# The RG-LRU stage of a hybrid decoder layer, staged over two channel chunks at a time instead of four

## The chip, the cores and the metric

The kernel runs on the 8 cores of one Trainium2 chip. Four sequences of 4,096 tokens are split in halves, one half for each core. There is no exchange between cores: a core that holds a second half also runs the recurrent stage over the first half of its sequence, to have the state at its start, and a core that holds a first half runs the same program on zeros. The metric is the device time of the slowest core, in microseconds (us).

## The reference, cut to what matters

```python
h = rmsnorm(x, norm_mix_g) * (1.0 + sc1) + sh1
x_rnn, y_rnn, u_pool, g_a, g_b = split(h @ w_in)
xr = causal_conv(x_rnn, conv_w, conv_b)                  # 4 taps along the tokens
r = sigmoid(block_diag(xr, w_rg_a) + b_rg_a)             # blocks of 256 channels
i = sigmoid(block_diag(xr, w_rg_x) + b_rg_x)
log_a = -8.0 * r * softplus(a_param)
a = exp(log_a);  mult = sqrt(-expm1(2.0 * log_a))        # mult = 1 for the first token
hr[t] = a[t] * hr[t-1] + (xr * i * mult)[t]              # a scan over the tokens
branch_a = (gelu(y_rnn) * hr) @ w_branch_a
branch_b = pool_branch(u_pool) @ w_branch_b
x = x + gt1 * ((sigmoid(g_a) * branch_a + sigmoid(g_b) * branch_b) @ w_out)
x = x + gt2 * (relu(norm2(x) @ w_up) ** 2 @ w_down)
return rmsnorm(x, final_g)
```

The model width is 1,024 and the sequence 4,096; the change touches only the lines from `x_rnn` to `gelu(y_rnn) * hr`.

## The kernel before, in words

The program is written for five queues (TensorE or PE, ScalarE or ACT, VectorE or DVE, GpSimd or POOL, and SP, which issues the DMAs). A small recorder (`S.op`, `S.dma`) puts each instruction at the end of its engine's queue in the order in which the Python runs, and derives the semaphore waits from the names of the buffers that an instruction reads and writes. An engine works through its queue strictly in that order, so the order of the Python calls is the schedule.

The recurrent stage has channels on the partitions and tokens along the free axis. The 1,024 channels are 8 chunks of 128; the tokens are 8 tiles `T` of 512. Tiles 0 to 3 (the first half, "history") only advance the recurrent state; tiles 4 to 7 ("main") also give the product `prodA`. Two neighbouring chunks are one block of the gate weights. The work buffers (`xs`, `xr`, `xrb`, `thr`, `thi`, `a2`, `t1`) have four places, `i` = 0 to 3, one for each chunk of a pass. A pass before covers four chunks and has three parts:

- `s12` projects a chunk (8 matmuls, L384), ACT copies the result into `xs` and scales it into `xr` (L388, L390), DVE adds the other three taps of the convolution (L394, three instructions a chunk) and casts to `xrb` (L397). POOL keeps the last three tokens in `xh` (L392).
- `s34` forms both gates from `xrb` (L414, two matmuls each; both chunks of a block are needed), ACT takes tanh into `thr` and `thi` (L417) and then exp in place in `thr` (L422), POOL squares it into `a2` (L424), DVE forms `t1` (L426).
- `s56` takes the square root of `a2` on ACT (L435), multiplies `t1` by it on POOL (L442), scans on DVE (L446) and saves the last state in `hst` on POOL (L451). In main tiles it also projects `y` (L460), takes gelu on ACT into `thi` (L463) and multiplies on POOL into `prodA` (L465). In tiles 0 and 4 DVE first corrects the first token of `a2` (L438, L440), ahead of POOL's multiply.

The main loop over passes `n` calls `s34(n)`, `s12(n+1)`, `s56(n)`. Between them stand, once in a token tile, the norm of the next tile (`norm_part1`, on ACT, L344 to L350, and `norm_part2`: 32 transposes on PE, L360, with 8 evictions by DVE, L363). `tick()` puts one step of a weight stream into the queues: a DMA of a 128-row strip into one of two staging buffers, and the cast of the strip before it on ACT (L240). The last `s12` starts streams of 8 strips into slots 3 and 0; slot 3 is the memory of `xs`, so the first of these casts waits until the last convolution has read `xs`. A stream of 8 more strips and a barrier end the stage; the pooling branch comes after it (its first DVE instruction is L563).

Of the kernel before, what the change touches and what calls it, by code (L numbers as in the profile page):

```python
# [135 lines left out]
def build_nc():  # L136
# [31 lines left out]
    with ExitStack() as st:  # L168
# [206 lines left out]

        def s12(T, sb2, hview, hkeys, last=False):
            for i in range(4):
                c = 4 * sb2 + i
                b = nb()
# [22 lines left out]

        def s34(T, sb2):
            for i in range(4):
                c = 4 * sb2 + i
                bl, j = i // 2, i % 2
                blk = 2 * sb2 + bl
                for (wg, dst, hb, dk) in ((wa_g, thr, DV_HBA, "thr"), (wi_g, thi, DV_HBX, "thi")):
                    b = nb()

                    def mmgate(e, j=j, b=b, wg=wg, blk=blk, bl=bl):
                        ins = None
                        for jj in range(2):
# [6 lines left out]
            for i in range(4):  # L420
                c = 4 * sb2 + i
                S.op("act", lambda e, i=i, c=c: e.activation(out=thr[:, i, :], in_=thr[:, i, :], func=AF.Exp, scale=DV(DV_M4, c), bias=DV(DV_M4, c)),  # L422
# [5 lines left out]

        def s56(T, sb2, hview, hkeys):
            main = T >= 4  # L430
            mt = T - 4
            m0 = mt * TT
            for i in range(4):
                c = 4 * sb2 + i
                S.op("act", lambda e, i=i: e.activation(out=a2[:, i, :], in_=a2[:, i, :], func=AF.Sqrt, scale=-0.25, bias=0.25),  # L435
# [3 lines left out]
                elif T == 4:  # L439
# [3 lines left out]
                     reads=[f"t1{i}", f"a2{i}"], writes=[f"t1{i}"])  # L443
            for i in range(4):
                c = 4 * sb2 + i
# [3 lines left out]
            for i in range(4):  # L449
                c = 4 * sb2 + i  # L450
                S.op("pool", lambda e, i=i, c=c: e.tensor_copy(out=hst[:, c:c + 1], in_=a2[:, i, TT - 1:TT]), reads=[f"a2{i}"], writes=[f"hst{c}"])  # L451
            if main:
                for i in range(4):
                    c = 4 * sb2 + i
                    b = nb()
# [19 lines left out]
        norm_part2(d0, k0)  # L475
        seq = [(T, sb2) for T in range(8) for sb2 in range(2)]
        s12(0, 0, d0, k0)
        for n, (T, sb2) in enumerate(seq):
            dst_fn, dkeys = hT_view(T)
            if (T, sb2) == (3, 0):  # L480
                S.op("pool", lambda e: e.tensor_copy(out=hTh[:], in_=hT_st[1][:, :, TT - 16:TT]), reads=dkeys, writes=["hTh"])
            if sb2 == 1 and T + 1 < 8:
                dn_, kn_ = hT_view(T + 1)
                norm_part2(dn_, kn_)
            s34(T, sb2)
            if n < 6:
                tick(2)
            if n == 6:
                flush()
                load_small(wpl, "S2c", w_pl)  # L490
            if sb2 == 0 and T + 1 < 8:
                norm_part1()
                if T + 2 < 8:
                    norm_load(T + 2)
            if n + 1 < len(seq):
                T2, sbn = seq[n + 1]
                dn, kn = hT_view(T2)
                if sbn == 0:
                    if T2 == 4:
                        S.op("dve", lambda e: e.tensor_scalar(out=xh[:], in0=xh[:], scalar1=FM, scalar2=None, op0=ALU.mult),  # L500
                             reads=[f"xh{c}" for c in range(8)] + ["vecs"], writes=[f"xh{c}" for c in range(8)])
# [400 lines left out]
```

How the kernel before makes its waits and increments, by code:

```python
            def body(e):  # L111
                for waits, fn, inc in self.q[engname]:
                    for sk, val in waits:
                        e.wait_ge(sems[sk], val)
                    if fn is not None:
                        ins = fn(e)
                        if inc is not None:
                            ins.then_inc(sems[inc[0]], inc[1])
```

## Time and profile before

| what | value |
|---|---|
| two executions, us | 1870.01 and 1986.82 (median 1928.42) |
| the profiled execution, us | 1873.9 |
| its span on the slowest core, us | 1872.4 (cores from 1855.8) |
| PE busy | 1189.5 us, 64% |
| DVE busy | 800.5 us, 43% |
| ACT busy | 740.4 us, 40% |
| POOL busy | 347.5 us, 19% |

The profiled execution agrees with the faster of the two executions. Busy shares are means over the whole span. The recurrent stage lies between about 95 and 745 us; in it no engine is busy for much more than 60% of the time, while PE is at 80% from there to the end.

### The profile page before, as it was taken

Reading aid. Unit: us, or ns where it says so; the run is one execution under the profiler, and the core shown is the slowest. Engines: PE = TensorE matmul, PEld = TensorE weight load, DVE = VectorE, ACT = ScalarE, POOL = GpSimd, SP = SyncE. Lnnn points to the kernel's source line nnn. Section 1 sums busy time; section 2 is a strip of 40 time slices with the busy share of each in tenths; the row PEclk is TensorE's granted clock in tenths of the full one; section 3 lists DMA queues with packets and bytes.
Section 4 is the critical chain, followed back from the end, with each engine's and each line's share of the span. In section 5 each row is a group of like instructions: output and inputs, shape, how many; then the busy total and the mean of one; then the engine's idle time right before and its main releaser. Section 6 shows DMA issues by size and latency. Waiting matters only on the chain.

```text
span 1872.4 us, 17521 instructions; the slowest of 8 cores (1855.8 to 1872.4 us)
## 1 busy us (share of the span) xinstructions
PE 1189.5 (64%) x5152; PEld 520.3 (28%) x5152; DVE 800.5 (43%) x1122; ACT 740.4 (40%) x1100; POOL 347.5 (19%) x389
## 2 busy tenths in 40 slices
PE   0235343365554731586675749767699999989993
PEld 0111121122222310132232324333344344434441
DVE  4057558657576641433334133544432122122115
ACT  2365674576646663011111411103543433433334
POOL 0015344344464551100101012310000000000000
PEclk9966576687776865798897879878799999999997
DMA  7520201101100035000000643436220121230004
GB/s 239 186 73 23 68 22 58 45 1 46 68 0 1 1 91 178 0 1 1 0 1 13 212 158 113 168 113 206 95 93 1 34 89 57 59 111 12 1 0 180
DMA packets 37534, 131.86 MB, mean 70 GB/s; under 512 B 3008, under 2 KB 6336, under 8 KB 37440
## 3 DMA queue, kind: packets, MB, share of 16 engines
q1 hardware_dynamic: 37440, 130.74, 20.9%
q8 instruction: 43, 0.70, 0.1%
q14 instruction: 51, 0.42, 0.1%
HBM read 122.34 MB, written 8.39 MB: 70 GB/s over the span
## 4 chain that ended last, share of the span: by engine, by line
PE 38%; DVE 19%; DMA 15%; ACT 13%; issue 11%; POOL 3%; SPq 1%; DVEq 1%; ACTq 0%; POOLq 0%
PE ps L802 12%; PE ps L788 10%; DVE xr L394 6%; PE ps L550 4%; DVE a L446 3%; DMA gtb<-w_in 3%; DMA gtb<-w_up 3%; PE ps L601 3%; PE ps L610 2%; POOL t L442 2%; ACT slot L240 2%; ACT thr L422 2%; DMA wTs<-w_adaT 2%; DMA gtb<-w_o 2%; DVE sa L563 2%
## 5 line engine op out<-in xcount | busy, mean ns | idle before, releaser
L802 PE MATMUL ps<-slot,ff 128*128 128x512 bf16 x1024 | 232.0, 389 | 33.3 <-ACT ff L792 33.3
L806 DVE TENSOR_TENSOR x<-ps,x 128x512 f32<-128x512 f32 x128 | 88.5, 692 | 346.5 <-PE ps L802 346.5
L788 PE MATMUL ps<-h2T,slot 128*128 128x512 bf16 x1024 | 223.6, 379 | 1.3 <-DVE h2T L728 1.3
L394 DVE SCALAR_TENSOR_TENSOR xr<-xs,vecs,xr 128x512 f32<-128x512 f32 x192 | 164.1, 855 | 131.2 <-ACT xr L390 112.3
L414 PE MATMUL ps<-xrb,wa_g 128*128 128x512 bf16 x128 | 59.6, 564 | 200.2 <-DVE hT_all L363 55.0
L791 ACT ACTIVATE rr<-ps 128x512 f32<-128x512 f32 x128 | 76.1, 595 | 266.8 <-PE ps L788 266.4
L802 PEld LDWEIGHTS ps<-slot,ff 128*128 128x128 bf16 x1024 | 101.1, 100 | 164.3 <-issue 51.9
L788 PEld LDWEIGHTS ps<-h2T,slot 128*128 128x128 bf16 x1024 | 100.1, 98 | 122.2 <-issue 1.5
L240 ACT ACTIVATE slot<-gtb 128x1024 bf16<-128x1024 f32 x72 | 76.0, 1056 | 114.4 <-DMA gtb<-w_up 52.8
L360 PE MATMUL ps<-ident,xn 128*128 128x128 bf16 x256 | 32.9, 305 | 134.1 <-ACT xn L350 95.2
L446 DVE TENSOR_TENSOR_SCAN a<-thr,hst,t 128x512 f32<-128x512 f32 x64 | 103.7, 1678 | 23.5 <-POOL t L442 18.2
L442 POOL TENSOR_TENSOR t<-t,a 128x512 f32<-128x512 f32 x64 | 105.0, 1670 | 24.9 <-ACT a L435 12.8
L584 PE MATMUL ps<-pmb,wpl 128*128 128x512 bf16 x64 | 29.4, 613 | 102.2 <-DVE pmb L569 69.8
L792 ACT ACTIVATE ff<-rr 128x512 bf16<-128x512 f32 x128 | 80.6, 630 | 11.8
L384 PE MATMUL ps<-hT_st,slot 128*128 128x512 bf16 x256 | 60.6, 398 | 30.7 <-ACT slot L219 27.3
L424 POOL TENSOR_TENSOR a<-thr 128x512 f32<-128x512 f32 x64 | 64.5, 1039 | 76.0 <-ACT thr L422 76.0
L414 PEld LDWEIGHTS ps<-xrb,wa_g 128*128 128x128 bf16 x128 | 14.0, 123 | 230.6 <-issue 228.7
L550 PE MATMUL ps<-hT_all,slot 128*128 128x512 bf16 x256 | 77.5, 470 | 0.0
L554 ACT ACTIVATE us<-ps 128x512 f32<-128x512 f32 x32 | 19.1, 597 | 142.6 <-PE ps L550 140.6
L679 POOL TENSOR_TENSOR mB<-tt,mB 128x512 bf16<-128x512 f32 x32 | 41.6, 1313 | 180.3 <-DVE tt L677 113.4
L665 PE MATMUL ps<-hT_all,slot 128*128 128x512 bf16 x256 | 64.7, 398 | 13.7 <-ACT slot L240 13.7
L392 POOL COPY xh<-xs 128x3 f32<-128x3 f32 x64 | 14.7, 230 | 313.5 <-ACT xs L388 164.1
(128 smaller groups left out, 1880.3 us busy)
## 6 DMA issues: line engine op xcount, KB each, us to landing
xt<-xin SPq DMA_DIRECT2D x12, 2048.0 KB, 9.9
gtb<-w_in SPq DMA_DIRECT2D x40, 512.0 KB, 4.2
wTb<-w_adaT SPq DMA_DIRECT2D x8, 2048.0 KB, 7.9
gtb<-w_up SPq DMA_DIRECT2D x24, 512.0 KB, 3.7
stgE<-w_dn SPq DMA_DIRECT2D x24, 512.0 KB, 4.1
wTs<-w_adaT SPq DMA_DIRECT2D x4, 2048.0 KB, 27.3
yout<-x SPq DMA_DIRECT2D x16, 512.0 KB, 4.1
gtb<-w_b SPq DMA_DIRECT2D x8, 512.0 KB, 4.4
```

The lines of the kernel that those rows point to most:

```text
L240: S.op("act", lambda e: e.activation(out=slot_t[:, kc, :], in_=st_t[:], func=AF.Identity), reads=[st_k], writes=[key] + list(extra))
L394: S.op("dve", lambda e, i=i, c=c, k=k: e.scalar_tensor_tensor(out=xr[:, i, :], in0=xs[:, i, k:k + TT], scalar=V(V_CW0 + k, c), in1=xr[:, i ...
L414: ins = e.matmul(ps[b][:, :], lhsT=wg[:, 2 * blk + jj, j * P:(j + 1) * P], rhs=xrb[:, 2 * bl + jj, :], start=(jj == 0), stop=(jj == 1))
L442: S.op("pool", lambda e, i=i: e.tensor_tensor(out=t1[:, i, :], in0=t1[:, i, :], in1=a2[:, i, :], op=ALU.mult), reads=[f"t1{i}", f"a2{i}"], ...
L446: S.op("dve", lambda e, i=i, c=c: e.tensor_tensor_scan(out=a2[:, i, :], data0=thr[:, i, :], data1=t1[:, i, :], initial=hst[:, c:c + 1], op ...
L550: ins = e.matmul(ps[b][:, :], lhsT=slots[3][:, k, c * P:(c + 1) * P], rhs=hT_all[:, k, m0:m0 + TT], start=(k == 0), stop=(k == 7))
L665: ins = e.matmul(ps[b][:, :], lhsT=slots[3][:, k, c * P:(c + 1) * P], rhs=hT_all[:, k, m0:m0 + TT], start=(k == 0), stop=(k == 7))
L788: ins = e.matmul(ps[b][:, :], lhsT=slots[us_][:, k, j * P:(j + 1) * P], rhs=h2T[:, k, m0:m0 + TT], start=(k == 0), stop=(k == 7))
L791: S.op("act", lambda e, b=b, i2=i2: e.activation(out=rr[i2][:], in_=ps[b][:, :], func=AF.Relu), reads=[f"ps{b}"], writes=[f"rr{i2}"])
L792: S.op("act", lambda e, j=j, i2=i2, fb=fb: e.activation(out=fb[:, j, :], in_=rr[i2][:], func=AF.Square), reads=[f"rr{i2}"], writes=[f"{fk} ...
L802: ins = e.matmul(ps[b][:, :], lhsT=fb[:, j, s * P:(s + 1) * P], rhs=slots[ds_][:, j, half * 512:(half + 1) * 512], start=(j == 0), stop=(j ...
L806: S.op("dve", lambda e, s=s, half=half, b=b, mt=mt: e.tensor_tensor(out=x1[:, mt * 4 + s, half * 512:(half + 1) * 512], in0=ps[b][:, :], i ...
```

## The change

Passes cover one block of two chunks instead of two blocks of four chunks; there are 32 passes `n = (T, blk)` instead of 16. The place of a chunk is `i = 2 * (blk % 2) + jj_`, so neighbouring passes use different places of the same buffers. The instructions on data are the same in number and size. `norm_part1` now follows the gates of block 0 of a tile, `norm_part2` precedes those of block 2. The ticks of the weight streams are spread anew: one in each of the first 12 passes (before: two in each of the first 6), and four at each of four places in the last two passes (before: three).

```diff
-        def s12(T, sb2, hview, hkeys, last=False):
-            for i in range(4):
-                c = 4 * sb2 + i
+        def s12(T, blk, hview, hkeys, last=False):
+            for jj_ in range(2):
+                i = 2 * (blk % 2) + jj_
+                c = 2 * blk + jj_
...
-        def s34(T, sb2):
-            for i in range(4):
-                c = 4 * sb2 + i
-                bl, j = i // 2, i % 2
-                blk = 2 * sb2 + bl
+        def s34(T, blk):
+            for jj_ in range(2):
+                i = 2 * (blk % 2) + jj_
+                c = 2 * blk + jj_
+                bl, j = blk % 2, jj_
...
-        seq = [(T, sb2) for T in range(8) for sb2 in range(2)]
+        seq = [(T, blk) for T in range(8) for blk in range(4)]
...
-            if sb2 == 1 and T + 1 < 8:
+            if blk == 2 and T + 1 < 8:
                 dn_, kn_ = hT_view(T + 1)
                 norm_part2(dn_, kn_)
-            s34(T, sb2)
-            if n < 6:
-                tick(2)
-            if n == 6:
+            s34(T, blk)
+            if n < 12:
+                tick(1)
+            if n == 12:
                 flush()
                 load_small(wpl, "S2c", w_pl)
-            if sb2 == 0 and T + 1 < 8:
+            if blk == 0 and T + 1 < 8:
                 norm_part1()
...
-                s12(T2, sbn, dn, kn, last=(n + 1 == len(seq) - 1))
-            if n >= 14:
-                tick(3)
-            s56(T, sb2, dst_fn, dkeys)
-            if n >= 14:
-                tick(3)
+                s12(T2, b2, dn, kn, last=(n + 1 == len(seq) - 1))
+            if n >= 30:
+                tick(4)
+            s56(T, blk, dst_fn, dkeys)
+            if n >= 30:
+                tick(4)
```

All loops of `s34` and `s56` are cut in the same way. The lines below `s12` move down by one to six in the new program (L414 becomes L415, L442 becomes L445, and so on).

ACT's queue in tile 3, from the last tanh and the exps (L422) of one pass over the `xs` and `xr` evictions of the next (L388, L390) to its square roots and the first tanh after them. Before:

```order
L417 ACTIVATE thi_81<-ps,dv_44 128x512
L422 ACTIVATE thr_80<-thr_80,dv_44 128x512 x4
L388 ACTIVATE xs_84<-ps 128x512
L390 ACTIVATE xr_79<-ps,vecs_43 128x512
L388 ACTIVATE xs_84<-ps 128x512
L390 ACTIVATE xr_79<-ps,vecs_43 128x512
L388 ACTIVATE xs_84<-ps 128x512
L390 ACTIVATE xr_79<-ps,vecs_43 128x512
L388 ACTIVATE xs_84<-ps 128x512
L390 ACTIVATE xr_79<-ps,vecs_43 128x512
L435 ACTIVATE a_40_82<-a_40_82 128x512 x4
L417 ACTIVATE thr_80<-ps,dv_44 128x512
```

Now, at the same place:

```order
L424 ACTIVATE thr_80<-thr_80,dv_44 128x512 x2
L389 ACTIVATE xs_84<-ps 128x512
L391 ACTIVATE xr_79<-ps,vecs_43 128x512
L389 ACTIVATE xs_84<-ps 128x512
L391 ACTIVATE xr_79<-ps,vecs_43 128x512
L438 ACTIVATE a_40_82<-a_40_82 128x512 x2
L418 ACTIVATE thr_80<-ps,dv_44 128x512
L418 ACTIVATE thi_81<-ps,dv_44 128x512
L418 ACTIVATE thr_80<-ps,dv_44 128x512
L418 ACTIVATE thi_81<-ps,dv_44 128x512
L424 ACTIVATE thr_80<-thr_80,dv_44 128x512 x2
L389 ACTIVATE xs_84<-ps 128x512
```

The same kinds of instruction follow each other in the same cycle, at half the length: the evictions for the next pass still stand behind the tanhs and exps of this one.

DVE's queue in the third tile, where the transposed norm is evicted (L363): the cast of the last chunk of a pass, the scans (L446, listed by its general name), the evictions, `t1`, and the convolution of the next pass. Before:

```order
L397 CAST xrb_85<-xr_79 128x512
L446 SCALAR_TENSOR_TENSOR a_40_82<-thr_80,hst_49,t_41_83 128x512 x4
L363 TENSOR_SCALAR hT_st_35_77<-ps,dv_44 128x512 x8
L426 SCALAR_TENSOR_TENSOR t_41_83<-thi_81,xr_79 128x512 x4
L387 COPY xs_84<-xh_47 128x3
L394 SCALAR_TENSOR_TENSOR xr_79<-xs_84,vecs_43,xr_79 128x512 x3
L397 CAST xrb_85<-xr_79 128x512
L387 COPY xs_84<-xh_47 128x3
L394 SCALAR_TENSOR_TENSOR xr_79<-xs_84,vecs_43,xr_79 128x512 x3
L397 CAST xrb_85<-xr_79 128x512
```

Now:

```order
L398 CAST xrb_85<-xr_79 128x512
L450 SCALAR_TENSOR_TENSOR a_40_82<-thr_80,hst_49,t_41_83 128x512 x2
L363 TENSOR_SCALAR hT_st_35_77<-ps,dv_44 128x512 x8
L428 SCALAR_TENSOR_TENSOR t_41_83<-thi_81,xr_79 128x512 x2
L388 COPY xs_84<-xh_47 128x3
L395 SCALAR_TENSOR_TENSOR xr_79<-xs_84,vecs_43,xr_79 128x512 x3
L398 CAST xrb_85<-xr_79 128x512
L388 COPY xs_84<-xh_47 128x3
L395 SCALAR_TENSOR_TENSOR xr_79<-xs_84,vecs_43,xr_79 128x512 x3
L398 CAST xrb_85<-xr_79 128x512
L450 SCALAR_TENSOR_TENSOR a_40_82<-thr_80,hst_49,t_41_83 128x512 x2
```

Two scans instead of four stand between the cast and the evictions, and the next scans come after two chunks of convolution.

POOL's queue in a main tile: squares (L424), `xh` copies (L392), the multiply of `t1` (L442), states (L451), `prodA` (L465). Before:

```order
L424 TENSOR_TENSOR a_40_82<-thr_80 128x512 x4
L392 COPY xh_47<-xs_84 128x3 x4
L442 TENSOR_TENSOR t_41_83<-t_41_83,a_40_82 128x512 x4
L451 COPY hst_49<-a_40_82 128x1 x4
L465 TENSOR_TENSOR prodA_75<-thi_81,a_40_82 128x512 x4
L424 TENSOR_TENSOR a_40_82<-thr_80 128x512 x4
L392 COPY xh_47<-xs_84 128x3 x4
L442 TENSOR_TENSOR t_41_83<-t_41_83,a_40_82 128x512 x4
```

Now:

```order
L426 TENSOR_TENSOR a_40_82<-thr_80 128x512 x2
L393 COPY xh_47<-xs_84 128x3 x2
L445 TENSOR_TENSOR t_41_83<-t_41_83,a_40_82 128x512 x2
L456 COPY hst_49<-a_40_82 128x1 x2
L471 TENSOR_TENSOR prodA_75<-thi_81,a_40_82 128x512 x2
L426 TENSOR_TENSOR a_40_82<-thr_80 128x512 x2
L393 COPY xh_47<-xs_84 128x3 x2
L445 TENSOR_TENSOR t_41_83<-t_41_83,a_40_82 128x512 x2
L456 COPY hst_49<-a_40_82 128x1 x2
L471 TENSOR_TENSOR prodA_75<-thi_81,a_40_82 128x512 x2
L426 TENSOR_TENSOR a_40_82<-thr_80 128x512 x2
L393 COPY xh_47<-xs_84 128x3 x2
```

The multiplies of `t1` stand behind the second `xh` copy of a pass, where they stood behind the fourth.

## Rows read from the trace of the kernel before

**Rows 1.** Timeline, DVE: last cast of passes 0, 8, 14 and 15.

```profile
107.14 0.43 DVE L397 CAST xrb<-xr 128x512 bf16<-128x512 f32 x1
...
398.67 1.30 DVE L397 CAST xrb<-xr 128x512 bf16<-128x512 f32 x1
...
629.77 1.30 DVE L397 CAST xrb<-xr 128x512 bf16<-128x512 f32 x1
...
662.08 0.43 DVE L397 CAST xrb<-xr 128x512 bf16<-128x512 f32 x1
```

**Rows 2.** Timeline of tile 2 (start us, us, instruction, [idle before <-releaser]), PE and ACT.

```profile
264.90 1.09 ACT L240 ACTIVATE slot<-gtb 128x1024 bf16<-128x1024 f32 x1
265.84 1.08 ACT L344 ACTIVATE xn<-xt 128x1024 bf16<-128x1024 f32 x1
...
276.34 0.57 ACT L388 ACTIVATE xs<-ps 128x512 f32<-128x512 f32 x1
...
299.24 1.01 PE L414 MATMUL ps<-xrb,wa_g 128*128 128x512 bf16 x2 [17.47 <-DVE hT_st L363]
...
300.39 1.28 ACT L417 ACT_TABLE_LOAD   x1 [17.27 <-PE ps L414]
...
301.68 0.69 ACT L417 ACTIVATE thr<-ps,dv 128x512 f32<-128x512 f32 x1
...
306.26 2.96 ACT L422 ACTIVATE thr<-thr,dv 128x512 f32<-128x512 f32 x4
...
309.08 0.63 ACT L388 ACTIVATE xs<-ps 128x512 f32<-128x512 f32 x1
```

**Rows 3.** Timeline of tile 2, DVE and POOL: a convolution and what follows it.

```profile
263.14 4.03 POOL L424 TENSOR_TENSOR a<-thr 128x512 f32<-128x512 f32 x4 [2.26 <-ACT thr L422]
...
277.76 2.48 DVE L394 SCALAR_TENSOR_TENSOR xr<-xs,vecs,xr 128x512 f32<-128x512 f32 x3 [5.63 <-ACT xr L390]
...
280.40 0.43 DVE L397 CAST xrb<-xr 128x512 bf16<-128x512 f32 x1 [0.17 <-DVE xr L394]
...
287.44 4.09 DVE L394 SCALAR_TENSOR_TENSOR xr<-xs,vecs,xr 128x512 f32<-128x512 f32 x3
...
287.60 6.45 POOL L442 TENSOR_TENSOR t<-t,a 128x512 f32<-128x512 f32 x4
291.63 1.30 DVE L397 CAST xrb<-xr 128x512 bf16<-128x512 f32 x1
292.85 5.81 DVE L446 TENSOR_TENSOR_SCAN a<-thr,hst,t 128x512 f32<-128x512 f32 x4
...
298.58 3.68 DVE L363 TENSOR_SCALAR hT_st<-ps,dv 128x512 bf16<-128x512 bf16 x8
```

**Rows 4.** Timeline, DVE: scans of tile 0, second pass.

```profile
177.97 7.59 DVE L446 TENSOR_TENSOR_SCAN a<-thr,hst,t 128x512 f32<-128x512 f32 x4 [1.53 <-POOL t L442]
```

**Rows 5.** Timeline of main tile 5: gates, tanh, exp; then a cast and its gate.

```profile
525.17 1.01 PE L414 MATMUL ps<-xrb,wa_g 128*128 128x512 bf16 x2 [12.36 <-DVE hT_all L363]
...
528.62 0.68 ACT L417 ACTIVATE thi<-ps,dv 128x512 f32<-128x512 f32 x1
...
531.63 1.28 ACT L422 ACT_TABLE_LOAD   x1
...
543.59 0.43 DVE L397 CAST xrb<-xr 128x512 bf16<-128x512 f32 x1
...
544.27 0.59 PE L414 MATMUL ps<-xrb,wa_g 128*128 128x512 bf16 x2 [0.40 <-DVE xs L387]
```

**Rows 6.** Waits from 101 to 745 us: total us, times, longest us.

```profile
ACT L417 <- DVE a L446: 32.2, 3, 11.3
...
ACT thr L417 <- DVE a L446: 23.5, 4, 7.9
...
ACT thi L417 <- POOL prodA L465: 17.5, 9, 6.3
```

**Rows 7.** Timeline, DVE, end of the stage: first pooling instruction.

```profile
745.07 1.26 DVE L563 TENSOR_TENSOR sa<-us 128x1054 f32<-128x1054 f32 x1 [11.50 <-ACT us L554]
```

More of the change, by code:

```diff
@@ L419, in s34 @@
                          reads=[f"ps{b}", "dvhba", "dvhbx"], writes=[f"{dk}{i}"])
-            for i in range(4):
-                c = 4 * sb2 + i
+            for jj_ in range(2):
+                i = 2 * (blk % 2) + jj_
+                c = 2 * blk + jj_
                 S.op("act", lambda e, i=i, c=c: e.activation(out=thr[:, i, :], in_=thr[:, i, :], func=AF.Exp, scale=DV(DV_M4, c), bias=DV(DV_M4, c)),
@@ L427, in s34, with s56 @@
                      reads=[f"thi{i}", f"xr{i}"], writes=[f"t1{i}"])
-        def s56(T, sb2, hview, hkeys):
+        def s56(T, blk, hview, hkeys):
             main = T >= 4
@@ L432, in s56 @@
             m0 = mt * TT
-            for i in range(4):
-                c = 4 * sb2 + i
+            for jj_ in range(2):
+                i = 2 * (blk % 2) + jj_
+                c = 2 * blk + jj_
                 S.op("act", lambda e, i=i: e.activation(out=a2[:, i, :], in_=a2[:, i, :], func=AF.Sqrt, scale=-0.25, bias=0.25),
@@ L443, in s56 @@
                      reads=[f"t1{i}", f"a2{i}"], writes=[f"t1{i}"])
-            for i in range(4):
-                c = 4 * sb2 + i
+            for jj_ in range(2):
+                i = 2 * (blk % 2) + jj_
+                c = 2 * blk + jj_
                 S.op("dve", lambda e, i=i, c=c: e.tensor_tensor_scan(out=a2[:, i, :], data0=thr[:, i, :], data1=t1[:, i, :], initial=hst[:, c:c + 1],
@@ L448, in s56 @@
                      reads=[f"thr{i}", f"t1{i}", f"hst{c}", f"a2{i}"], writes=[f"a2{i}"])
-            for i in range(4):
-                c = 4 * sb2 + i
+            for jj_ in range(2):
+                i = 2 * (blk % 2) + jj_
+                c = 2 * blk + jj_
                 S.op("pool", lambda e, i=i, c=c: e.tensor_copy(out=hst[:, c:c + 1], in_=a2[:, i, TT - 1:TT]), reads=[f"a2{i}"], writes=[f"hst{c}"])
             if main:
-                for i in range(4):
-                    c = 4 * sb2 + i
+                for jj_ in range(2):
+                    i = 2 * (blk % 2) + jj_
+                    c = 2 * blk + jj_
                     b = nb()
@@ L475, in build_nc @@
         norm_part2(d0, k0)
-        seq = [(T, sb2) for T in range(8) for sb2 in range(2)]
+        seq = [(T, blk) for T in range(8) for blk in range(4)]
         s12(0, 0, d0, k0)
-        for n, (T, sb2) in enumerate(seq):
+        for n, (T, blk) in enumerate(seq):
             dst_fn, dkeys = hT_view(T)
-            if (T, sb2) == (3, 0):
+            if (T, blk) == (3, 0):
                 S.op("pool", lambda e: e.tensor_copy(out=hTh[:], in_=hT_st[1][:, :, TT - 16:TT]), reads=dkeys, writes=["hTh"])
-            if sb2 == 1 and T + 1 < 8:
+            if blk == 2 and T + 1 < 8:
                 dn_, kn_ = hT_view(T + 1)
                 norm_part2(dn_, kn_)
-            s34(T, sb2)
-            if n < 6:
-                tick(2)
-            if n == 6:
+            s34(T, blk)
+            if n < 12:
+                tick(1)
+            if n == 12:
                 flush()
                 load_small(wpl, "S2c", w_pl)
-            if sb2 == 0 and T + 1 < 8:
+            if blk == 0 and T + 1 < 8:
                 norm_part1()
@@ L495, in build_nc @@
             if n + 1 < len(seq):
-                T2, sbn = seq[n + 1]
+                T2, b2 = seq[n + 1]
                 dn, kn = hT_view(T2)
[L498 to L501, printed above, removed]
-                s12(T2, sbn, dn, kn, last=(n + 1 == len(seq) - 1))
-            if n >= 14:
-                tick(3)
-            s56(T, sb2, dst_fn, dkeys)
-            if n >= 14:
-                tick(3)
-            if (T, sb2) == (3, 1):
+                if b2 == 0 and T2 == 4:
+                    S.op("dve", lambda e: e.tensor_scalar(out=xh[:], in0=xh[:], scalar1=FM, scalar2=None, op0=ALU.mult),
+                         reads=[f"xh{c}" for c in range(8)] + ["vecs"], writes=[f"xh{c}" for c in range(8)])
+                s12(T2, b2, dn, kn, last=(n + 1 == len(seq) - 1))
[4 more added lines that the diff above has]
+                tick(4)
+            if (T, blk) == (3, 3):
                 S.op("dve", lambda e: e.tensor_scalar(out=hst[:], in0=hst[:], scalar1=FM, scalar2=None, op0=ALU.mult),
```

## The prediction, made before the changed kernel was run

> **What bounds the kernel now.** I read the share of each engine first, then the chain that ended last, then the timeline of the recurrent stage engine by engine. No engine fills that stage, so its length is a chain of waits, and the timeline shows which. Take the moment at which DVE has cast the last chunk of a pass. PE then runs the gates, ACT loads the tanh table and runs tanh and exp, and only then, because its queue is in order, the evictions that feed the next convolution; DVE convolves four chunks, casts, and the circle closes [rows 2, 3]. DVE idles in ACT's part and ACT in DVE's part. The four casts in [rows 1] measure it: from the end of the convolution of pass 0 (107.14 + 0.43 = 107.57 us) to that of pass 8 (399.97), the history tiles 0 to 3 take 292.4 us; to that of pass 14 (631.07), tiles 4 to 6 take 231.1; the last step to pass 15 (662.51) takes 31.4. Together 554.9 us. Then follow the weight strips and, at 745.07, the pooling branch [rows 7]. The change moves only these stretches.
>
> **One turn of the circle with two chunks.** No buffer makes the next pair's evictions wait, but they still stand behind this pair's tanh and exp on ACT, so the turn stays serial. From the end of a cast: 0.25 us to the gate (543.59 + 0.43 to 544.27) [rows 5]; 1.15 from the gate to ACT's start and 1.29 for the table load (299.24 to 300.39 to 301.68); tanh goes at 0.57 (eight from 301.68 to 306.26), four make 2.28; exp at 0.71 (four from 306.26 to 309.08), two make 1.42; from the first eviction to the convolution 1.42 (276.34 to 277.76) [rows 2, 3]. Sum 7.81 us.
>
> Convolution: one chunk every 3.23 us undisturbed (277.76 to 287.44 is three chunks). The last chunk of a pass is slower, because POOL starts to multiply `t1` as soon as the last `xh` copy lets it: three taps take 4.09 instead of 2.48 and the cast 1.30 instead of 0.43, under four multiplies in 6.45, 1.61 each [rows 3]. Before, this hit one chunk in four; now it hits one in two, but with two multiplies only. They start 0.16 after the taps and last 3.22, so until 3.38; at the disturbed speed (2.48/4.09 = 0.61) about 2.05 of 2.48 us of taps are done by then, the rest ends at 3.81, and with a gap of 0.1 and a cast of 0.43 the chunk takes 4.34, against 2.64 + 0.43 = 3.07 undisturbed (277.76 to 280.40, and the cast). A history pair costs 7.81 + 3.23 + 4.34 = **15.4 us**, or 14.1 where POOL comes too late to disturb: in tiles 0 and 4 its multiply waits for DVE's fix of the first token, behind the casts.
>
> In main tiles gelu leaves a table that serves tanh, so no load precedes it, but the exp needs one (531.63). The fourth tanh starts 3.45 after the first gate (525.17 to 528.62) [rows 5], since the gates run at the lower clock level: two matmuls take 1.01, against 0.59 at the upper level right after other work (544.27). I keep the lower, because PE will idle some 6 us in each turn. The lead is 0.25 + 3.45 + 0.57 + 0.15 + 1.29 + 1.42 + 1.42 = 8.55, the pair **16.1**, undisturbed 14.85.
>
> Once a tile: the norm lies on ACT between exp and eviction, 10.5 us as before (265.84 to 276.34) [rows 2]. At block 2 the gates wait for PSUM banks that the transposed norm holds until DVE has evicted it, and DVE scans first. Four scans took 5.73 (292.85 to 298.58), and the gate came 0.66 after them [rows 2, 3]; two scans make 2.9, so the gate comes at 3.5 instead of 0.25: 3.3 us, where the four cost 6. In tiles 0 and 4 the scans start 1.6 after the cast (the 1.53 of idle time in [rows 4]) and two take 3.8, so 5.8 us. A strip's cast costs 0.94 (264.90 to 265.84).
>
> **The sum.** Tile 0: 4 x 14.1 + 10.5 + 5.8 + three casts 2.8 = 75.5. Tile 1: 4 x 15.4 + 10.5 + 3.3 + four casts 3.8 = 79.2. Tile 2: 75.4 + 0.9 = 76.3. Tile 3, with the two casts of `wpl`: 77.3. History: 308.3 against 292.4, +15.9. Tile 4: 4 x 14.85 + 10.5 + 5.8 = 75.7; tiles 5 and 6: 4 x 16.1 + 13.8 = 78.2 each. Together 232.1 against 231.1, +1.0. Tile 7 up to its last convolution: 2 x 16.1 + 14.85 = 47.1 against 31.4 (its last pair is undisturbed, because ACT waits for a strip there), +15.7; but the first convolution is two chunks shorter, so everything starts 6.4 earlier. Net before the tail: +26.2 us.
>
> Where it goes: history pays for twice as many gate latencies, table loads and eviction leads (4 x 4.1 us a tile instead of 2 x 4.1) and gets back half of the scans ahead of the evictions. Main gets back as well what tanh waited for `prodA` to free `thi` (17.5 us) [rows 6], since neighbouring pairs now use other places, and about breaks even.
>
> **Moved and free edits.** The tail runs from the last convolution (662.51) to the first pooling instruction (745.07), 82.6 us, and is paced by 24 strips through two buffers. Less other work of ACT lies among the strips now (two pairs of `s56` and one of `s34`, about 15 us instead of 22), but more strips stand ahead of the barrier, so PE's first pooling matmuls start later against the last strip [rows 7]; I take -2, between -10 and +3. The strips of the `y` weights are all in by pass 8 and are needed from pass 16. SP's load of the next tile of `x` follows the norm as before. The fixes, state copies and `xh` copies keep their number, on POOL and DVE in times in which these wait for ACT; without that cover a 0.2 us copy each. POOL has about 10 us of work in a turn of 16. The square-root and gelu loads, twice as many, fall while DVE convolves; ACT is then done about 14.5 us into a main turn, and if it were later the next tanh would pay.
>
> Forecast: 1873.9 + 26.2 - 2 = **1898 us**, +1.3%. The sum stands against the profiled execution; the median of the two runs (1928.42) lies between it and an execution over 100 us longer, so I measure changes from 1873.9.
>
> **A rule against the change.** The trace prices a switch of ACT's table at 1.28 us of load, with the first tanh 1.30 after its start. The change adds one such load on the circle for every second pair, 16 in all, 20.5 us of the sum above. The Trainium skill, "ScalarE: Activation LUTs", section "Table sets: the hidden batching unit", says to do all calls of one set before going to another, which speaks against shorter passes; its section "What ACT_TABLE_LOAD costs" adds a drain of 1.38 us to each load. By that figure, as an estimate, the 16 loads would cost 22 us more and the time would be 1920; the trace shows no such drain beside the load, so the sum goes without it.
>
> **Rivals.** *The waits go and nothing replaces them.* The waits of ACT for the scans (32.2 + 23.5) and for `prodA` (17.5) are 73.2 us [rows 6], and the new places end them. If the added leads hid behind other work, the time would be 1873.9 - 73.2 = 1801. For it speaks that no engine is full. Against it: the waits for scans are long (up to 11.3) because they contain the convolution that ACT would wait for anyway; the gate's own result comes at most 1 to 2 us before the first scan ends. It would need the next pair's evictions ahead of this pair's tanh, and the order shows them behind. 6%.
>
> *DVE stands still while POOL multiplies.* If the second chunk of a pair pays for the two multiplies in full, at the 1.01 us that POOL needs alone (263.14: four in 4.03) [rows 3], that is 2.02 instead of 1.27 in each of the 22 disturbed pairs: +16.5, 1915. If it pays what the last of four chunks paid, cast included (1.61 + 0.87 = 2.48), +26.6, 1925. It decides the sign by the 2% bound from 1.9 us a pair on. For it: both orders start POOL's multiply with the last chunk. Against it: half as many multiplies are queued, and in [rows 3] the two engines together did more than one after the other would. 22%.
> The Trainium skill, "SBUF — State Buffer", section "Who interferes with whom", calls the port pair that DVE and GpSimd share an exclusive lock, which is the case of 1915. The trace does not agree fully: under that rule three taps among 2.5 multiplies would need 5.0 us, and took 4.09.
>
> **Chances.** A measurement of this kernel tells about 2% (1836 to 1911) from no change. Forecast 72%, from 1875 (gates at the upper clock level: 0.42 less in 16 history turns and 1.1 less in 15 main ones, -23; or no disturbance at all, 22 x -1.27 = -28) to 1911. Rival of the shared port 22%, up to 1925. Rival of the vanished waits 6%. Cutting off the latter and a little above, the range is 1870 to 1926. Faster by over 2%: 6%; within 2%: 70%; slower: 24%.
>
> **What would show it.** Right: the cast ends of successive pairs 15 to 16.5 us apart; ACT idle before each first tanh, released by PE and no more by DVE's scan or POOL; four loads of the tanh table in a history tile; taps at 0.82 in the first chunk of a pair and slower in the second. Wrong: pairs at 13 us or less (a part of the circle overlaps that I hold serial), a first tap that waits for DVE's own scans, or gates that run at the upper level.

## The result, and the profile after

The changed kernel takes 1903.56 us (median of 9 executions, 1897.86 to 1999.79) against 1874.68 us for the kernel before, run beside it (6 executions). The ratio is **1.0153, interval 1.0131 to 1.0175**: the change makes the kernel slower by about 29 us. The medians contain some executions in which one die was disturbed; every ratio here leaves those out.

The page of the changed kernel, span and busy times:

```profile
span 1902.0 us, 17281 instructions; the slowest of 8 cores (1885.7 to 1902.0 us)
...
PE 1178.1 (62%) x5054; PEld 517.3 (27%) x5152; DVE 801.6 (42%) x1122; ACT 798.1 (42%) x1140; POOL 338.0 (18%) x389
```

The span grew by 29.6 us (1872.4 before). ACT's busy time grew by 57.7 us (740.4 before), the only engine with clearly more of it; the others agree with before to 12 us. So no engine became the bound, and the answer must again be looked for in the chain of waits. First the two moments that bracket it: the last cast of the last pass, and the first pooling instruction (the rows that answer to [rows 1, 7]).

```profile
695.18 0.43 DVE L398 CAST xrb<-xr 128x512 bf16<-128x512 f32 x1
...
776.33 1.26 DVE L568 TENSOR_TENSOR sa<-us 128x1054 f32<-128x1054 f32 x1 [5.15 <-ACT us L559]
```

The last convolution ends at 695.61 instead of 662.51 (+33.1), the tail after it takes 80.7 instead of 82.6, and pooling starts 31.3 later. The whole loss therefore lies in the recurrent stage. Now one turn of the circle in a history tile, timeline of tile 2, to be read against [rows 2, 3], with the four engines in order of time:

```profile
282.47 0.43 DVE L398 CAST xrb<-xr 128x512 bf16<-128x512 f32 x1
...
283.15 1.01 PE L415 MATMUL ps<-xrb,wa_g 128*128 128x512 bf16 x2 [18.83 <-DVE xrb L398]
...
284.24 1.28 ACT L418 ACT_TABLE_LOAD   x1 [7.21 <-PE ps L415]
...
285.54 0.69 ACT L418 ACTIVATE thr<-ps,dv 128x512 f32<-128x512 f32 x1
...
287.83 1.53 ACT L424 ACTIVATE thr<-thr,dv 128x512 f32<-128x512 f32 x2
289.24 0.61 ACT L389 ACTIVATE xs<-ps 128x512 f32<-128x512 f32 x1
...
290.70 2.47 DVE L395 SCALAR_TENSOR_TENSOR xr<-xs,vecs,xr 128x512 f32<-128x512 f32 x3 [1.86 <-ACT xr L391]
...
293.95 4.09 DVE L395 SCALAR_TENSOR_TENSOR xr<-xs,vecs,xr 128x512 f32<-128x512 f32 x3
294.12 3.38 POOL L445 TENSOR_TENSOR t<-t,a 128x512 f32<-128x512 f32 x2
298.14 0.43 DVE L398 CAST xrb<-xr 128x512 bf16<-128x512 f32 x1
298.49 2.45 DVE L450 TENSOR_TENSOR_SCAN a<-thr,hst,t 128x512 f32<-128x512 f32 x2
```

From cast end to cast end (282.90 to 298.57) this is 15.67 us for two chunks. Everything follows everything else: ACT had stood still for 7.21 us until the gate released it, DVE for 1.86 us until the eviction did, and while DVE runs its taps ACT has only the square roots. The circle has the same stations as before; it is run 32 times instead of 16, and its first half (cast to first tap, 7.8 us) does not get shorter by half when the number of chunks does.

Waits from 101 to 780 us (total us, times, longest us), against [rows 6] and, for the gates, these two rows of the kernel before (101 to 745 us):

```profile
ACT L417 <- PE ps L414: 84.8, 6, 18.2
...
ACT thr L417 <- PE ps L414: 46.0, 5, 15.0
```

Now:

```profile
ACT L418 <- PE ps L415: 87.8, 13, 9.3
...
ACT thr L418 <- PE ps L415: 61.2, 28, 8.4
...
ACT L418 <- DVE a L450: 15.9, 3, 5.7
```

The waits of tanh for `prodA` (17.5 before) are gone, those for the scans fell from 55.7 to 15.9. The waits for the gates are 18 us longer, in 41 waits instead of 11. In sum ACT waits less than before, and is busy for 412.3 us of the stage instead of 340.9; most of the difference are table loads, 75 instead of 34. That is an account of ACT's time and not yet a cause. ACT's groups in the stage, first to last cast (busy us, mean ns | idle ahead):

```profile
L438 ACT ACT_TABLE_LOAD x23 | 29.5, 1283 | 0.4
L418 ACT ACT_TABLE_LOAD x17 | 21.8, 1283 | 110.2 <-PE ps L415 87.8 <-DVE a L450 15.9 <-remote 6.4
L469 ACT ACT_TABLE_LOAD x14 | 18.0, 1283 | 0.2
L424 ACT ACT_TABLE_LOAD x14 | 18.0, 1283 | 0.2
```

The loads for the square roots (L438) and gelu (L469) stand behind the evictions, in time in which DVE convolves; those for tanh (L418) and exp (L424) stand on the circle, 31 instead of 14. What they are worth there, an experiment below decides. A turn in a main tile (tile 6), against [rows 5]:

```profile
566.67 0.43 DVE L398 CAST xrb<-xr 128x512 bf16<-128x512 f32 x1
...
567.36 1.01 PE L415 MATMUL ps<-xrb,wa_g 128*128 128x512 bf16 x2 [5.47 <-DVE xrb L398]
...
568.46 0.69 ACT L418 ACTIVATE thr<-ps,dv 128x512 f32<-128x512 f32 x1 [3.41 <-PE ps L415]
569.32 0.69 ACT L418 ACTIVATE thi<-ps,dv 128x512 f32<-128x512 f32 x1 [0.17 <-PE ps L415]
...
571.02 0.69 ACT L418 ACTIVATE thi<-ps,dv 128x512 f32<-128x512 f32 x1 [0.17 <-PE ps L415]
571.73 1.28 ACT L424 ACT_TABLE_LOAD   x1
```

The four tanhs come 0.85 apart (568.46 to 571.02), each after a short wait for PE, because two gate matmuls take 1.01 us there: the lower of TensorE's two clock levels (1.2 GHz; the granted clock from 567.36 to 571.02 is 0.50), after 5.47 us of idle time. Main pairs take 16.64.

### The profile page after: what moved, and what is told of

Its sections match the earlier page's. It is cut to its first block, busy times and chain, and to the rows that moved or that the text cites. A ratio compares the mean times of both kernels' runs of the same rounds, so it can differ in the third digit from the quotient of the medians.

```text
span 1902.0 us, 17281 instructions; the slowest of 8 cores (1885.7 to 1902.0 us)
## 1 busy us (share of the span) xinstructions
PE 1178.1 (62%) x5054; PEld 517.3 (27%) x5152; DVE 801.6 (42%) x1122; ACT 798.1 (42%) x1140; POOL 338.0 (18%) x389
## 4 chain that ended last, share of the span: by engine, by line
PE 37%; DVE 19%; ACT 16%; DMA 15%; issue 9%; DVEq 1%; SPq 1%; another core or an unknown queue 0%; ACTq 0%; POOL 0%; POOLq 0%
PE ps L807 11%; PE ps L793 10%; DVE xr L395 9%; PE ps L555 4%; PE ps L415 3%; DMA gtb<-w_in 3%; DMA gtb<-w_up 3%; PE ps L606 2%; PE ps L615 2%; ACT thr L424 2%; ACT slot L240 2%; DVE junkf L292 2%; DMA wTs<-w_adaT 2%; DVE sa L568 2%; ACT xn L344 2%
## 5 line engine op out<-in xcount | busy, mean ns | idle before, releaser
L415 PE MATMUL ps<-xrb,wa_g 128*128 128x512 bf16 x122 | 63.9, 622 | 306.3 <-DVE xrb L398 194.9
L807 PE MATMUL ps<-slot,ff 128*128 128x512 bf16 x1003 | 227.9, 386 | 34.9 <-ACT ff L797 33.9
L395 DVE SCALAR_TENSOR_TENSOR xr<-xs,vecs,xr 128x512 f32<-128x512 f32 x192 | 182.9, 953 | 151.4 <-ACT xr L391 131.5
L445 POOL TENSOR_TENSOR t<-t,a 128x512 f32<-128x512 f32 x64 | 98.6, 1560 | 42.4 <-ACT a L438 18.1
L415 PEld LDWEIGHTS ps<-xrb,wa_g 128*128 128x128 bf16 x128 | 13.9, 127 | 334.7 <-issue 334.7
L450 DVE TENSOR_TENSOR_SCAN a<-thr,hst,t 128x512 f32<-128x512 f32 x64 | 86.7, 1396 | 33.6 <-POOL t L445 33.6
L385 PE MATMUL ps<-hT_st,slot 128*128 128x512 bf16 x256 | 68.2, 426 | 28.1 <-ACT slot L219 28.1
L428 DVE SCALAR_TENSOR_TENSOR t<-thi,xr 128x512 f32<-128x512 f32 x64 | 55.4, 873 | 45.4 <-ACT thi L418 45.2
L670 PE MATMUL ps<-hT_all,slot 128*128 128x512 bf16 x250 | 64.3, 399 | 13.9 <-ACT slot L240 13.4
L679 PE MATMUL ps<-prodA,slot 128*128 128x512 bf16 x252 | 63.6, 395 | 14.0 <-DVE tt L682 13.9
```

Of the source, the lines that this page charges most:

```text
L385: ins = e.matmul(ps[b][:, :], lhsT=slots[0][:, k, c * P:(c + 1) * P], rhs=hview(k), start=(k == 0), stop=(k == 7))
L395: S.op("dve", lambda e, i=i, c=c, k=k: e.scalar_tensor_tensor(out=xr[:, i, :], in0=xs[:, i, k:k + TT], scalar=V(V_CW0 + k, c), in1=xr[:, i ...
L445: S.op("pool", lambda e, i=i: e.tensor_tensor(out=t1[:, i, :], in0=t1[:, i, :], in1=a2[:, i, :], op=ALU.mult), reads=[f"t1{i}", f"a2{i}"], ...
L807: ins = e.matmul(ps[b][:, :], lhsT=fb[:, j, s * P:(s + 1) * P], rhs=slots[ds_][:, j, half * 512:(half + 1) * 512], start=(j == 0), stop=(j ...
```

## The experiments

Each ratio is to the kernel before, run beside it. Times of passes are differences between the ends of the last casts of successive passes.

**Is it the port that DVE and POOL share?** The rival that I gave 22%. POOL's multiply of `t1` is left out of both kernels:

```diff
-                S.op("pool", ... tensor_tensor(out=t1[:, i, :], in0=t1[:, i, :], in1=a2[:, i, :], op=ALU.mult) ...)
```

before_nomult: 

> The kernel before, with POOL's multiply of t1 by a2 left out (the scan takes t1 as DVE left it). Theory (a serial circle, paid once per pass): the disturbed last chunk of 10 passes gets 2.5 us shorter (-25), scans in tiles 0 and 4 need not wait for POOL (-9), prodA comes earlier in main tiles (-12): about 1829 us. Rival (the shared port between DVE and POOL makes the change slower): the same here, but see the sister run.

after_nomult: 

> The changed kernel, with POOL's multiply of t1 by a2 left out. Theory: 22 disturbed second chunks get 1.55 us shorter (-34) and the late scans of tiles 0 and 4 go (-6): about 1863 us, and it stays some 30 us behind the kernel before without that multiply, as the two are 28 apart with it. Rival (shared port): with the multiply gone the two kernels come within 8 us of each other.

Measured: 1826.14 us (ratio 0.9744, 0.9723 to 0.9765) and 1857.52 us (0.9914, 0.9897 to 0.9931). Both get faster by 46 to 48 us, so the multiply costs much, but in sum it costs both kernels the same: the distance between them is 31 us without it and 29 us with it. The multiply as a whole is not what makes the change slower. The chunks under it do cost the changed kernel more (22 of them 1.62 us each, 36 us, against 10 of 2.50, 25 us); what else hangs on the multiply, by difference, cost the kernel before more. Without the multiply a history pair is at 14.04 and a plain main pair at 15.02, the undisturbed 14.1 and 14.85 of the forecast.

**Are the additional table loads the price?** Square root becomes identity and gelu becomes tanh in the recurrent stage, so that both need no other table:

```diff
-AF.Sqrt
+AF.Identity
-AF.Gelu_apprx_tanh
+AF.Tanh
```

before_onetable: 

> The kernel before, with identity in place of the square root of a2 and tanh in place of gelu, so that only the norm still switches ACT's table in the recurrent stage. Theory: one table load a tile leaves the circle (8 x 1.29 = -10): about 1864 us. Rival (table loads are hidden, the loss is all gate and eviction latency): 1874.

after_onetable: 

> The changed kernel with the same two functions replaced. Theory: three table loads a tile leave the circle (24 x 1.29 = -31): about 1871 us, so that the distance to the kernel before with one table shrinks from 28 to about 7 us. Rival (table loads are hidden): 1902, and the distance stays 28.

Measured: 1857.49 us (0.9907, 0.9884 to 0.993) and 1883.25 us (1.0044, 1.0021 to 1.0067). Here I missed. The distance should have fallen from 29 us to 7 and fell to 26. The stage from the first cast to the last shows what the loads themselves bring: the changed kernel's goes from 593.9 to 576.3 (-17.6), that of before from 554.9 to 543.3 (-11.6). So the additional loads explain 6 us of the stage, not 20. ACT's timeline of the changed kernel with one table shows why, a turn that still has a load (after the norm) and one that has none:

```profile
285.01 1.28 ACT L418 ACT_TABLE_LOAD   x1 [7.21 <-PE ps L415]
...
288.60 1.53 ACT L424 ACTIVATE thr<-thr,dv 128x512 f32<-128x512 f32 x2
...
303.52 0.69 ACT L418 ACTIVATE thr<-ps,dv 128x512 f32<-128x512 f32 x1 [9.41 <-PE ps L415]
...
305.23 0.69 ACT L418 ACTIVATE thr<-ps,dv 128x512 f32<-128x512 f32 x1 [0.22 <-PE ps L415]
...
306.61 1.51 ACT L424 ACTIVATE thr<-thr,dv 128x512 f32<-128x512 f32 x2
```

With the load, exp comes 3.59 after ACT's start (285.01 to 288.60), without it 3.09 (303.52 to 306.61). Of a load of 1.28 us only 0.5 is gained, because PE delivers the gates in the meantime: without the load each tanh waits for the next gate. The load hides behind gates at the lower clock level. In plain main turns the way from cast to first tap got 1.3 to 1.6 shorter (8.77 to between 7.2 and 7.5), but the pairs fell by only 0.9 (16.64 to 15.7): the first tap now comes while POOL still squares, and took up to 1.41 (at 627.48) instead of 0.75. In both cases the next thing was late when the load was gone.

**Is the circle serial?** The decisive edit: in the changed kernel the convolution of the next pair, with its evictions on ACT, is called ahead of this pair's gates, tanh and exp.

```diff
+            if n + 1 < len(seq):
+                ...
+                s12(T2, b2, dn, kn, last=(n + 1 == len(seq) - 1))
             s34(T, blk)
...
-            if n + 1 < len(seq):
-                ...
-                s12(T2, b2, dn, kn, last=(n + 1 == len(seq) - 1))
```

skew1: 

> The changed kernel with one call moved: s12 of the next pair stands ahead of s34 of this one, so ACT evicts for the next convolution before it runs this pair's tanh and exp. Theory (the circle is serial because these evictions stand behind tanh and exp): DVE convolves while ACT runs tanh and exp, a pair takes about 13.5 us instead of 15.6 to 16.6, about 1840 us. Rival (the stage is held by the engines' own work, the shared port or PE's lower clock): no change, 1890 to 1910.

Measured: 1832.5 us, 0.9777 (0.9759 to 0.9795). ACT's and DVE's timeline in tile 5:

```profile
466.20 0.81 ACT L391 ACTIVATE xr<-ps,vecs 128x512 f32<-128x512 f32 x1
...
466.84 4.10 DVE L395 SCALAR_TENSOR_TENSOR xr<-xs,vecs,xr 128x512 f32<-128x512 f32 x3
466.86 0.73 ACT L418 ACTIVATE thr<-ps,dv 128x512 f32<-128x512 f32 x1
...
470.64 1.52 ACT L424 ACTIVATE thr<-thr,dv 128x512 f32<-128x512 f32 x2
...
485.94 0.60 ACT L389 ACTIVATE xs<-ps 128x512 f32<-128x512 f32 x1 [6.99 <-PE ps L385]
```

Directly behind the eviction, at 466.86, ACT starts the tanh of the pair before without any wait, and DVE runs the taps of the next pair at the same time (466.84). In the changed kernel these two stand one after the other. This one move is worth 71 us and beats both kernels. The time is near the 1840 expected, but the pair of 13.5 is reached only in some turns: 13.4 for the first pair of tiles 2 and 3, 15.0 for those of tile 7, and 16 to 21 in most others. So the time came out partly by luck. The move needs the change's alternating places: with the old places the eviction ahead of the tanh would overwrite an `xr` that is still wanted.

**What if the end of the pass is late, not the eviction?** This was meant to leave the evictions where the change has them, and to run only `s56` (square roots, multiplies, scans, gelu and products) one pass later:

```diff
-            s56(T, blk, dst_fn, dkeys)
+            for Tp, bp in ([seq[n - 1]] if n > 0 else []) + ([(T, blk)] if n + 1 == len(seq) else []):
+                dp, kp = hT_view(Tp)
+                s56(Tp, bp, dp, kp)
```

skew2: 

> The changed kernel with s56 (square root, multiply, scan, gelu) one pass later, after s34 of the next pair; s12 stays where the change has it. Theory: the circle from a cast over gates, tanh, exp and evictions to the next cast keeps its length, because s56 was not on it: 1895 to 1910 us. Rival (scans and square roots pace the stage): faster by 20 us or more.

The kernel that ran as skew2 also contained the move of skew1, so this text does not fit it. It measured 1841.85 us, 0.9825 (0.9811 to 0.984), and is to be compared with skew1: running `s56` later costs 9 us there. A tanh waits again for the products of the pass before (timeline):

```profile
445.89 0.69 ACT L418 ACTIVATE thi<-ps,dv 128x512 f32<-128x512 f32 x1 [2.54 <-POOL prodA L471]
```

The edit as it was meant, alone, ran as lag56: 

> The changed kernel with one move: the square roots, multiplies, scans, states and (in main tiles) gelu and products of a pair run one pass later, behind the evictions and the convolution of the next pair but one; the evictions stay where the change has them, behind this pair's tanh and exp. This is the kernel that the expectation of skew2 describes. Theory of the serial circle (cast, gate, tanh, exp, eviction, convolution): nothing of what is moved lies on it, so history pairs stay at 15.0 to 15.8 us; in main tiles the tanh of the next pair then needs a place that the products free only after the cast and two scans, so each main pair gains nothing or loses up to 1 us. Time 1895 to 1915 us. Rival, the moved part is what holds the turn (square roots and their table load ahead of the tanh on ACT): the pairs fall towards those of skew1, 13.5 to 15 us, and the time to 1880 us or less.

Measured: 1929.49 and 1930.1 us (two executions) against 1870.06 to 1875.42 (five of the kernel before): a ratio of 1.031, without an interval. What is moved does not hold the turn, as the theory says: the history pairs of tiles 2 and 3 that no norm delays stay at 15.7 to 16.3. The loss is larger than I expected: the plain main pairs of tiles 6 and 7 went from 16.64 to between 17.95 and 18.3 (timeline, tile 6):

```profile
614.04 0.69 ACT L418 ACTIVATE thr<-ps,dv 128x512 f32<-128x512 f32 x1 [4.88 <-PE ps L415]
616.62 0.69 ACT L418 ACTIVATE thi<-ps,dv 128x512 f32<-128x512 f32 x1 [1.89 <-POOL prodA L471]
```

The second tanh waits 1.89 for a place, and with it everything behind it on ACT, the evictions too. It would have come 0.86 after the first in any case (568.46 to 569.32 in the changed kernel) and comes 2.58 after it.

**What are the alternating places worth?** Two edits. In the kernel before, gelu of the second pass of main tiles writes to another buffer, so that `thi` is free:

```diff
+gl, gk = (xn[:, i, 0:TT], f"xn{i}") if sb2 == 1 else (thi[:, i, :], f"thi{i}")
```

before_gelown: 

> The kernel before with one part of what the change gives: in the second pass of each main tile gelu writes to the memory of xn (in bf16, free at that time) instead of thi, so that the next tanh need not wait for POOL's prodA. Theory: three waits of 6.3, 4.4 and 4.4 us end, with some small ones, about -16: 1858 us. Rival (the wait only moves to the scan or to the next buffer): 1874.

Measured: 1860.05 us, 0.9904 (0.9884 to 0.9924), by the ratio 18 us less (14 to 22). So the wait for `prodA` [rows 6] was real cost before.

And in the changed kernel all pairs use the same places:

```diff
-                i = 2 * (blk % 2) + jj_
+                i = jj_
...
-                bl, j = blk % 2, jj_
+                bl, j = 0, jj_
```

after_sameplace: 

> The changed kernel with one part undone: every pair uses the same two places of the work buffers (i = 0, 1) instead of changing between two pairs of places. Theory (the short turns cost latency, and the changing places give back the waits of tanh for the scan and for prodA): in history tiles a turn gets about 0.5 us longer (tanh waits for the scan of the pair before), in main tiles about 2.6 (tanh into thi waits for prodA), and more behind the late scans of tiles 0 and 4: about 1945 us. Rival (other places give nothing, these waits only contain other work): 1895 to 1910.

Measured: 1933.66 us, 1.0303 (1.0247 to 1.036). The plain main pairs go from 16.65 to 17.95, with the row that the theory wants (timeline, tile 6):

```profile
591.44 0.69 ACT L418 ACTIVATE thr<-ps,dv 128x512 f32<-128x512 f32 x1 [3.51 <-PE ps L415]
593.96 0.69 ACT L418 ACTIVATE thi<-ps,dv 128x512 f32<-128x512 f32 x1 [1.84 <-POOL prodA L471]
```

That the history pairs would pay 0.5 each for scans was wrong, they stay at 15.7; only turns whose scans come late do (from the second to the third pass of tile 0, 17.46 instead of 15.0). In sum the alternating places give back 1.5% of the time, 28 us, with some 11 us of uncertainty to either side.

**Does the lower clock level set the lead?** After each pair but the last two, PE gets matmuls that nobody reads (28 in history, 18 in main tiles), to shorten its idle time ahead of the gates:

```diff
+            for k in range(28):  # 18 in main tiles
+                e.matmul(ps[bw][:, :], lhsT=slots[0][:, k % 8, 0:P], rhs=dst_fn(k % 8), ...)
```

after_warm: 

> The changed kernel with matmuls added that nobody reads: 28 after each history pair and 18 after each main pair, while DVE convolves. They change no result; they keep PE busy until shortly before the next gates. Theory: if the gates then run at the upper clock level, the first comes 0.42 us earlier and in main tiles the fourth tanh 1.1 us earlier, -23 in all: about 1880 us. Rival (the level does not matter, or the added matmuls delay the gates): 1902 or more.

Measured: 1895.87 us, 1.0101 (1.0037 to 1.0166). By the ratios that is 10 us less than the changed kernel, half of what I expected, but the two intervals overlap, so the times alone do not show it. The traces agree with it: the stage goes from 593.9 to 584.1. PE's timeline shows that the edit reached its aim only in part:

```profile
222.51 0.59 PE L415 MATMUL ps<-xrb,wa_g 128*128 128x512 bf16 x2 [4.82 <-DVE hT_st L363]
...
587.40 1.01 PE L415 MATMUL ps<-xrb,wa_g 128*128 128x512 bf16 x2 [12.45 <-DVE xrb L398]
...
606.76 0.59 PE L415 MATMUL ps<-xrb,wa_g 128*128 128x512 bf16 x2 [2.82 <-DVE hT_all L363]
...
622.40 1.01 PE L415 MATMUL ps<-xrb,wa_g 128*128 128x512 bf16 x2 [2.88 <-DVE xrb L398]
```

After 2.82 us of idle time the two gates took 0.59 (the upper level, granted clock 1.00), after 12.45 us they took 1.01 (granted clock 0.50) as in the changed kernel. But the idle time just before does not decide by itself: at 222.51 the gates took 0.59 after 4.82 us, at 622.40 they took 1.01 after 2.88 us. Where the gates ran at the upper level the turn was shorter (the last of tile 5 15.63 instead of 16.64). So the clock level is a part of the lead, about 10 us of the sum as far as this edit reached.

**Can the order be improved further?** skew1, with the second part of the norm (`norm_part2`) also moved behind the gates of block 2:

```diff
-            if blk == 2 and T + 1 < 8:
-                norm_part2(dn_, kn_)
             s34(T, blk)
+            if blk == 2 and T + 1 < 8:
+                norm_part2(dn_, kn_)
```

skew3: 

> The kernel skew1 (s12 of the next pair ahead of s34) with the transposes of the next tile's norm, and their evictions by DVE, moved behind s34 of block 2. In skew1 ACT sits idle for 7.0 us in a tile there, because the matmuls of s12 stand behind the transposes on PE and these wait for DVE's scan. Theory: most of these 7 us go in each of 7 tiles: about 1800 us. Rival (DVE is the bound there by then, the wait only moves): 1825 to 1835.

Measured: 1831.34 us, 0.9751 (0.9699 to 0.9803), not told apart from skew1. The waits of skew1 from 101 to 700 us (the row at 485.94 above is one of ACT's), then those of skew3, say why:

```profile
PE ps L415 <- DVE xrb L398: 108.4, 19, 11.8
...
ACT xs L389 <- PE ps L385: 68.2, 14, 10.4
```

```profile
PE ps L415 <- DVE xrb L398: 136.1, 19, 16.9
...
ACT xs L389 <- PE ps L385: 42.5, 14, 8.6
```

ACT's eviction waits 26 us less for PE, and PE's gates wait 28 us more for the cast. The wait moved one station on.

## Why the prediction was right or wrong

**The step that failed is the one from the sum to the chances.** The prediction says that "a measurement of this kernel tells about 2% (1836 to 1911) from no change", for which it shows no row, and so put its own forecast of +1.3% under "within 2%", at 70%. The executions of both kernels agree far better: the interval of the ratio is 0.22% to either side, and the measured +1.5% is clear of no change. By that measure nearly the whole range of the forecast (1875 to 1911) is a slowdown, and the sum itself said so. The point "from 1.9 us a pair on" from which the port rival was to decide the sign rests on the same 2% and falls with it. Inside the sum, two terms were too small: the disturbed second chunk (4.34, measured 4.62) and the lead of a main pair (8.55, measured 8.77).

**The rest of the sum was close.** The net before the tail was put at +26.2 and came out at +33.1; the tail at -2, and was -1.9; the earlier start at 6.4, and was 5.8. The tiles, first the forecast: 75.5 and 74.5, 79.2 and 79.6, 76.3 and 76.8, 77.3 and 78.2, 75.7 and 77.1, 78.2 and 79.3, 78.2 and 79.8, 47.1 and 48.7. History did get much slower (309.0 against 292.4); tiles 4 to 6 lost 5.1 where +1.0 was forecast. A part of this agreement is luck. The late gates of block 2 cost 2.7 to 2.9 a tile, not 3.3, which hides some of the two terms. And tile 4 was forecast undisturbed, with pairs of 14.85; they took 16.24, because POOL's squares now met two taps of the first chunk (1.39 and 1.33 instead of 0.75 each), while the tile's two norm turns came out shorter.

**The disturbed chunk.** The prediction spread the slowdown evenly over the time in which POOL multiplies ("at the disturbed speed") and let the last sixth run at full speed. The chunk of tile 2 shown above, instruction by instruction (timeline), has another pattern; the last row is a pair of multiplies in tile 4, with DVE waiting for them:

```profile
293.95 0.75 DVE L395 SCALAR_TENSOR_TENSOR xr<-xs,vecs,xr 128x512 f32<-128x512 f32 x1
294.12 1.71 POOL L445 TENSOR_TENSOR t<-t,a 128x512 f32<-128x512 f32 x1
294.81 1.57 DVE L395 SCALAR_TENSOR_TENSOR xr<-xs,vecs,xr 128x512 f32<-128x512 f32 x1
295.79 1.71 POOL L445 TENSOR_TENSOR t<-t,a 128x512 f32<-128x512 f32 x1
296.48 1.56 DVE L395 SCALAR_TENSOR_TENSOR xr<-xs,vecs,xr 128x512 f32<-128x512 f32 x1
...
451.83 2.48 POOL L445 TENSOR_TENSOR t<-t,a 128x512 f32<-128x512 f32 x2 [3.11 <-DVE a L443]
```

The first tap, begun before POOL, takes 0.75 as always. Then the two engines take turns: the multiply ends 1.13 after the tap (295.83 after 294.70), the next tap 0.55 after the multiply (296.38), and so on. In all 44 such pairs of the trace the tap ends 0.55 after the multiply. So the last tap, too, pays for a whole turn of POOL: it ends 0.54 after the second multiply (297.50). The chunk takes 0.28 more than forecast in each of the 22 pairs counted, 6 us. Without taps beside it the multiply takes 1.26 (two in 2.48), not the 1.01 that the prediction read from the squares at 263.14, another instruction.

**The lead in main tiles.** The fourth tanh starts 3.66 after the first gate (567.36 to 571.02), where [rows 5] gave 3.45. In those rows of the kernel before the clock had risen on the way (granted clock 0.62 from 525.17 to 528.62); in the changed kernel it stays at the lower level until the fourth tanh (0.50). With the 0.28 of the chunk this makes the plain main pair 16.64 instead of 16.1.

**A term was right in size and wrong in cause.** The table load stands on the circle with its 1.28 us, and the turn has the length that the sum gave it. But "16 in all, 20.5 us of the sum" is not what it costs: taking the loads away narrows the distance by 6 us of stage, as the gates at the lower clock level, or POOL's squares, are the next thing late. Loads cost each kernel by itself 17 to 20 us (the two one-table kernels), but they are not most of what makes the shorter pass slower. The rule of the Trainium skill ("ScalarE: Activation LUTs", "Table sets: the hidden batching unit") to batch calls by table set agrees with the former; no run here batches them. The load starts at 284.24 and the first tanh at 285.54, 1.30 later. The additional drain of 1.38 us that the section "What ACT_TABLE_LOAD costs" of the same page of the Trainium skill states does not appear there.

**The rivals.** *The waits go and nothing replaces them* was half a truth. Most of them do go (57 of the 73.2 us); the same-place kernel shows that the new places are worth 28 us. But the leads that the change adds cost, by difference, about twice that (29 lost plus 28 given back make 57; the forecast's own 4.1 us for each of 16 additional turns make 66). The forecast had said what it would need, "the next pair's evictions ahead of this pair's tanh", and skew1 shows that this edit goes most of the way (1832.5; that rival's time was 1801). *DVE stands still while POOL multiplies* is not the cause of the slowdown, since the distance stays without the multiply. As a mechanism it was nearer than I held: I argued that the two engines together do more than one after the other would, and the single rows show them taking turns, with an overlap of 0.1 to 0.2 at each change. A disturbed chunk costs 1.62 over the 3.00 of an undisturbed one: more than my 1.27, less than the 2.02 of that rival.

**What was to be seen.** The plain pairs at 14.9 to 16.6 in history tiles and 16.2 to 16.65 in main; ACT idle ahead of the first tanh, released by PE but for three waits for scans (15.9 us); the taps at 0.82 in the first chunk of a pair (three in 2.47) and slower in the second (4.09). Most main pairs and those of tile 1 are a little beyond the band given, those of tile 0 a little below. None of the signs against the forecast came: no plain pair falls to 13 us, and from 470 us on every first gate of a pair runs at 1.01 for two.

## What to carry to other kernels

Cutting a pass in half pays only if the chain from one pass to the next has something to overlap with. In queues that run in order, first write down the circle (here cast, gate, tanh, exp, eviction, taps) and ask which call must stand ahead of which for two engines to work at once; halving the pass alone bought free buffers (about 28 us) and paid a second set of latencies (about 57 us, by difference), while the same halving with one call moved took 2.2% off the kernel before. And settle beforehand what the measurement can tell: with an interval of 0.22% to either side, a difference of 1.5% is a clear loss and not "no change".

## What the runs showed of the hardware that was not expected

A table load on the chain was worth less than its length: removing one of 1.28 us in a history turn gained 0.5 in most cases, because tanh then waited for gate matmuls at the lower clock level, 0.85 apart. In plain main turns it gained 0.9, because the first tap then met POOL's squares.

The clock level of the gates changed from turn to turn within one kernel (after_warm): 0.59 or 1.01 for the same two matmuls. The idle time just ahead of them does not sort the cases: 0.59 after 4.82 us, 1.01 after 2.88 us.

DVE's taps and POOL's multiplies take turns, instruction by instruction: a tap that begins under a multiply ends 0.55 us after it and takes 1.57 instead of 0.75. Without the multiplies both kernels gain 46 to 48 us, more than the change under study moves, and none of the orders tried removes that.
